# Second expert matrix in 2 MB transfers of 16 KB runs, with its activations transposed by every fourth column

### What does this kernel compute?

```python
def clamped_swiglu(h):
    x_glu, x_lin = h[..., ::2], h[..., 1::2]
    x_glu = jnp.minimum(x_glu, SWIGLU_LIMIT)
    x_lin = jnp.clip(x_lin, -SWIGLU_LIMIT, SWIGLU_LIMIT)
    return x_glu * jax.nn.sigmoid(SWIGLU_ALPHA * x_glu) * (x_lin + 1.0)
...
    def expert_block(args):
        xb, e = args
        hb = clamped_swiglu(xb @ w1[e] + b1[e])
        return hb @ w2[e] + b2[e]
```

### Which lines change?

The second matrix is loaded in two transfers of 2 MB, each filling two neighbouring slots; a partition gets four adjacent rows of 4 KB, one run of 16 KB. A table `PIECES` names the slot with which each transfer begins and how many slots it fills, and waits and semaphores follow it. So that one matmul finds the activations that belong to row 4p + i of the piece on partition p, the transposes take every fourth column of the activations, and the four column blocks of the first product are laid out so that each half of the partitions holds 512 neighbouring activations. The first loads of slots 8 and 9, and those of 10 and 11, become one each.

```diff
@@ -43,6 +43,8 @@
 SLOT = 2048
 NSLOT = 16
 CHUNKS = 12
+W1_ROWS, W2_ROWS = 2, 4
+PIECES = {**{c: W1_ROWS for c in range(0, 8, W1_ROWS)}, **{c: W2_ROWS // 2 for c in range(8, 12, W2_ROWS // 2)}}
 GROUP = 4
 TURNS = NE // GROUP
 NLIST = 32
@@ -338,8 +340,8 @@
         pos_ready = sem("onehot_ready")
         list_ready = sem("list_ready")
         pads_ready = sem("pads_ready")
-        ld = [sem(f"slot_loaded{s}") for s in range(NSLOT)]
-        pair_ld = [sem(f"slot_pair_loaded{s}") for s in range(NSLOT // 2)]
+        ld = {(s, w): sem(f"slots{s}_to_{s + w - 1}_loaded") for s, w in
+              sorted({(n % NSLOT, PIECES[n % CHUNKS]) for n in range(GROUP * CHUNKS) if n % CHUNKS in PIECES})}
         chunk_used = sem("chunk_used")
         t_full, t_free = sem("turn_full"), sem("turn_free")
         h_full, h_used = sem("hidden_full"), sem("hidden_used")
@@ -382,25 +384,29 @@
         def chunk_src(e, part):
 
             if part < 8:
-                src = expert_w1[0, ds(e, 1), P * part:P * part + 2 * P, :]
-                return src.rearrange("o (p k) n -> p (o k) n", k=2)
+                src = expert_w1[0, ds(e, 1), P * part:P * (part + W1_ROWS), :]
+                return src.rearrange("o (p k) n -> p (o k) n", k=W1_ROWS)
             m = part - 8
-            src = expert_w2[0, ds(e, 1), 2 * P * m:2 * P * (m + 1), :]
-            return src.rearrange("o (p k) n -> p (o k) n", k=2)
+            src = expert_w2[0, ds(e, 1), 2 * P * m:2 * P * m + W2_ROWS * P, :]
+            return src.rearrange("o (p k) n -> p (o k) n", k=W2_ROWS)
 
         def slot_dst(slot, part):
-            width = 2 if part < 8 else 1
-            return ring[:, slot * SLOT:(slot + width) * SLOT].rearrange("p (k n) -> p k n", k=2)
-
-        def paired(n):
-
-            return n % CHUNKS < 8
+            rows = W1_ROWS if part < 8 else W2_ROWS
+            return ring[:, slot * SLOT:(slot + PIECES[part]) * SLOT].rearrange("p (k n) -> p k n", k=rows)
+
+        def begins(n):
+
+            return n % CHUNKS in PIECES
+
+        def piece_of(c):
+
+            first_ = max(m for m in PIECES if m <= c % CHUNKS) - c % CHUNKS + c
+            return first_ % NSLOT, PIECES[first_ % CHUNKS]
 
         def loads_of(c):
 
-            if paired(c):
-                return pair_ld[c % NSLOT // 2], 2, sum(paired(m) for m in range(c % NSLOT // 2 * 2, c + 1, NSLOT))
-            return ld[c % NSLOT], 1, 1
+            same = [m for m in range(GROUP * CHUNKS) if begins(m) and piece_of(m) == piece_of(c)]
+            return ld[piece_of(c)], len(same), sum(m <= c for m in same)
 
         def take_parts(eng, t):
 
@@ -508,27 +514,27 @@
                 sp.dma_start(b2raw[32 * i:32 * i + 32, :], expert_b2[0]).then_inc(in_name["b2"], 16)
             sp.dma_start(g2b, norm2_g.partition_broadcast(P)).then_inc(in_name["g2b"], 16)
             first(6)
-            for c, g in ((8, "uh1"), (9, "uh3"), (4, "ua3"), (2, "ua3")):
+            for c, g in ((8, "uh3"), (4, "ua3"), (2, "ua3")):
                 wait_filled(sp, g)
                 first(c)
-            for c in (10, 11, 12, 14):
-                for s in (c, c + 1)[:2 if paired(c) else 1]:
+            for c in (10, 12, 14):
+                for s in range(c, c + PIECES[c % CHUNKS]):
                     wait_unit_used(sp, max(n for n in range(len(UNITS)) if s in (UNIT_RAW[n], UNIT_HI[n % 2])))
                 first(c)
 
             with sp.Fori(0, TURNS - 1) as it:
                 for c in range(GROUP * CHUNKS):
                     n = c + NSLOT
-                    if paired(n) and n % 2:
+                    if not begins(n):
                         continue
-                    last = c + paired(n)
+                    last = c + PIECES[n % CHUNKS] - 1
                     wait_used(it * GROUP + last // CHUNKS, it * (GROUP * 10) + 10 * (last // CHUNKS), last % CHUNKS)
                     sp.dma_start(slot_dst(n % NSLOT, n % CHUNKS),
                                  chunk_src(it * GROUP + n // CHUNKS, n % CHUNKS)).then_inc(loads_of(n % 48)[0], 16)
             for n in range((TURNS - 1) * GROUP * CHUNKS + NSLOT, NCH):
-                if paired(n) and n % 2:
+                if not begins(n):
                     continue
-                e, part = divmod(n - NSLOT + paired(n), CHUNKS)
+                e, part = divmod(n - NSLOT + PIECES[n % CHUNKS] - 1, CHUNKS)
                 wait_used(e, 10 * e, part)
                 sp.dma_start(slot_dst(n % NSLOT, n % CHUNKS), chunk_src(n // CHUNKS, n % CHUNKS)).then_inc(loads_of(n % 48)[0], 16)
 
@@ -538,7 +544,7 @@
                 with sp.Fori(0, n_over) as i:
                     e = sp.value_load(olist[0:1, ds(i, 1)], min_val=0, max_val=NE - 1)
                     sp.wait_ge(y_full, i + NE)
-                    for c in (0, 2, 4, 6, 8, 9, 10, 11):
+                    for c in PIECES:
                         sp.dma_start(slot_dst(c, c), chunk_src(e, c)).then_inc(loads_of(c)[0], 16)
             for t in range(TT):
                 for w in range(2):
@@ -881,8 +887,8 @@
                     kk = 4 * half + k
                     for t in range(2):
                         for a in range(3):
-                            first_col = kk // 2 * 2 * P + kk % 2
-                            mm = pe.matmul(bank[:, k * P:(k + 1) * P], parts[:, a, t, first_col:first_col + 2 * P - 1:2],
+                            first_col = kk // W1_ROWS * W1_ROWS * P + kk % W1_ROWS
+                            mm = pe.matmul(bank[:, k * P:(k + 1) * P], parts[:, a, t, first_col:first_col + W1_ROWS * (P - 1) + 1:W1_ROWS],
                                            sel[:, t, :], start=(t == 0 and a == 0), stop=(t == 1 and a == 2))
                 mm.then_inc(t_full, 1)
 
@@ -892,18 +898,18 @@
                 pe.wait_ge(h_used, count)
                 for b in range(2):
                     for h in range(2):
-                        c = 2 * b + h
+                        c = 2 * h + b
                         pe.matmul(hid[h * 64:(h + 1) * 64, b, :], selB[:, pos, :], b1p[:, c * 512:(c + 1) * 512],
                                   start=True, stop=False, skip_group_check=True)
                 pe.wait_ge(t_free, gathered)
                 for k in range(8):
                     slot = (c0 + k) % NSLOT
-                    if k % 2 == 0:
-                        pe.wait_ge(pair_ld[slot // 2], nth[k])
+                    if begins(k):
+                        pe.wait_ge(loads_of(c0 + k)[0], nth[k])
                     w = ring[:, slot * SLOT:(slot + 1) * SLOT]
                     for b in range(2):
                         for h in range(2):
-                            c = 2 * b + h
+                            c = 2 * h + b
                             mm = pe.matmul(hid[h * 64:(h + 1) * 64, b, :], cols[:, k, :], w[:, c * 512:(c + 1) * 512],
                                            start=False, stop=(k == 7), skip_group_check=True)
                     if k < 7:
@@ -914,7 +920,7 @@
                 pe.wait_ge(hact_ready, count)
                 pe.wait_ge(t_free, use)
                 for i in range(4):
-                    mm = pe.transpose(tbk[:, i * P:(i + 1) * P], hact[:, i // 2, (i % 2)::2], ident)
+                    mm = pe.transpose(tbk[:, i * P:(i + 1) * P], hact.rearrange("p b n -> p (b n)")[:, i::4], ident)
                 mm.then_inc(t_full, 1)
 
             def second(pos, odd, c0, nth, count, turned):
@@ -927,12 +933,12 @@
                 pe.wait_ge(t_free, turned)
                 for m in range(4):
                     slot = (c0 + 8 + m) % NSLOT
-                    pe.wait_ge(ld[slot], nth[8 + m])
+                    if begins(8 + m):
+                        pe.wait_ge(loads_of(c0 + 8 + m)[0], nth[8 + m])
                     w = ring[:, slot * SLOT:(slot + 1) * SLOT].rearrange("p (k n) -> p k n", k=2)
                     for kk in range(2):
                         f = 2 * m + kk
-                        b, half, r = f // 4, (f // 2) % 2, f % 2
-                        lhs = hT[:, 2 * b + r, half * 64:(half + 1) * 64]
+                        lhs = hT[:, f % 4, f // 4 * 64:(f // 4 + 1) * 64]
                         for h in range(2):
                             wd = h ^ odd
                             mm = pe.matmul(ybk[h * 64:(h + 1) * 64, :], lhs, w[:, kk, wd * 512:(wd + 1) * 512],
```

### Where does the old version spend its time?

The page is one execution under the profiler, slowest core; times in us unless marked ns, Lnnn a source line. Parts: engine busy times, 40 slices in busy tenths (PEclk is TensorE's granted clock), DMA queues, the critical chain, the costliest instruction groups (busy, mean ns, idle before and its releaser), DMA issues.

```text
span 1203.1 us, 14544 instructions
## 1 busy us (share of the span) xinstructions
PE 1074.7 (89%) x5828; PEld 515.0 (43%) x5829; DVE 366.9 (30%) x667; ACT 186.3 (15%) x273; POOL 63.3 (5%) x30
## 2 busy tenths in 40 slices
PE   6978999968998999899989988998998899989987
PEld 5755879844333333333333333333333333333333
DVE  6898754762212121212121212121121212121212
ACT  5422533341001000100100010001000100010000
POOL 0554000310000000000000000000000000000000
PEclk9998999989999999999999999999999999999999
DMA  8430629857999999999999999999999999999995
GB/s 282 140 97 4 192 89 308 312 215 288 426 427 425 426 426 427 427 426 427 426 425 427 426 425 427 426 426 427 427 426 427 426 426 426 426 427 427 427 426 219
DMA packets 61811, 436.39 MB, mean 363 GB/s; under 512 B 6408, under 2 KB 24025, under 8 KB 28857
## 3 DMA queue, kind: packets, MB, share of 16 engines
q1 hardware_dynamic: 60696, 433.09, 87.6%
q10 hardware_dynamic: 1090, 2.96, 0.8%
HBM read 434.98 MB, written 1.05 MB: 362 GB/s over the span
## 4 chain that ended last, share of the span: by engine, by line
PE 63%; DMA 20%; DVE 11%; ACT 4%; issue 2%; DVEq 0%; SPq 0%; ACTq 0%
PE ps L907 27%; DMA ring<-in_expert_w 19%; PE ps L938 15%; PE ps L960 3%; PE ps L885 3%; ACT shared L1215 3%; PE ps L598 2%; PE ps L600 2%; PE ps L599 2%; PE ps L917 2%; DVE ring L1377 1%; PE ps L896 1%; DVE shared L1600 1%; DVE slot_parts L424 1%; DMA ring<-in_w_in 1%
## 5 line engine op out<-in xcount | busy, mean ns | idle before, releaser
L907 PE MATMUL ps<-ring,shared 128*64 128x512 f32 x2048 | 449.5, 593 | 17.4 <-DMA ring<-in_expert_w 17.4
L907 PEld LDWEIGHTS ps<-ring,shared 128*64 128x64 f32 x2048 | 146.4, 137 | 302.2 <-issue 258.7
L938 PE MATMUL ps<-ring,shared 128*64 128x512 f32 x1024 | 231.8, 606 | 11.5 <-ACT shared L1215 11.5
L1600 DVE TENSOR_SCALAR shared<-ps 128x512 f32<-128x512 f32 x32 | 22.1, 692 | 426.2 <-PE ps L907 426.2
L938 PEld LDWEIGHTS ps<-ring,shared 128*64 128x64 f32 x1024 | 72.4, 139 | 152.1 <-issue 136.9
L1225 ACT ACTIVATE shared<-shared 128x512 f32<-128x512 f32 x32 | 20.2, 630 | 754.7 <-DVE shared L1600 754.7
L1613 DVE COPY shared<-ps 64x512 f32<-64x512 f32 x32 | 21.8, 683 | 319.4 <-PE ps L938 319.4
L960 PE MATMUL ps<-shared 128*128 128x512 f32 x128 | 59.2, 605 | 12.5 <-DVE shared L1614 12.5
L598 PE MATMUL ps<-u_parts,slot_parts 128*128 128x256 f32 x224 | 66.2, 296 | 2.4 <-DVE slot_parts L424 1.1
L885 PE MATMUL ps<-sel,shared 128*128 128x128 bf16 x816 | 52.6, 222 | 17.5 <-ACT shared L1215 16.2
L600 PE MATMUL ps<-u_parts,slot_parts 128*128 128x256 f32 x224 | 65.1, 290 | 0.0
(11 more groups left out here) (248 smaller groups left out, 842.6 us busy)
## 6 DMA issues: line engine op xcount, KB each, us to landing
ring<-in_expert_w SPq DMA_DIRECT2D x128, 2048.0 KB, 28.4
ring<-in_expert_w SPq DMA_DIRECT2D x128, 1024.0 KB, 31.2
ring<-in_w_in SPq DMA_DIRECT2D x17, 1024.0 KB, 5.6
ring<-in_w_out SPq DMA_DIRECT2D x4, 1024.0 KB, 8.6
ring<-in_w_hyena_up SPq DMA_DIRECT2D x2, 1024.0 KB, 6.5
ring<-in_w_attn_up SPq DMA_DIRECT2D x4, 512.0 KB, 11.9
xh<-in_x SPq DMA_DIRECT2D x2, 512.0 KB, 3.7
out<-xh SPq DMA_DIRECT2D x4, 256.0 KB, 2.4
```

Of the source, the lines that this page charges most:

```text
L907: mm = pe.matmul(hid[h * 64:(h + 1) * 64, b, :], cols[:, k, :], w[:, c * 512:(c + 1) * 512], start=False, stop=(k == 7), skip_group_check= ...
L938: mm = pe.matmul(ybk[h * 64:(h + 1) * 64, :], lhs, w[:, kk, wd * 512:(wd + 1) * 512], start=False, stop=(f == 7), skip_group_check=True)
L1600: v.tensor_scalar(glu, hid[:, :, 0::2], LIMIT, None, ALU.min).then_inc(glu_ready, 1)
```

### How fast was the old version?

| what | value |
|---|---|
| time, median of 3 runs | 1206.63 us (1205.93 to 1207.84) |
| profiled execution, its own time | 1204.93 us |
| span of the profiled execution | 1203.1 us |
| TensorE matmuls, busy | 1074.7 us (89%) |
| VectorE, busy | 366.9 us (30%) |
| ScalarE, busy | 186.3 us (15%) |
| moved by DMA | 436.39 MB, 61811 packets, mean 363 GB/s |
| granted TensorE clock, mean | 0.983 |
| expert weights, 2 MB transfers | 128, median 28.4 us from issue to landing |
| expert weights, 1 MB transfers | 128, median 31.2 us from issue to landing |

### Did it help?

New time over old: 0.9965, so close to no change.

| | before | after |
|---|---|---|
| time, median of 20 runs each | 1208.43 us | 1204.46 us |
| ratio to the kernel before | | 0.9965, 95% interval 0.9955 to 0.9974 |
| span of the profiled execution | 1203.1 us | 1199.9 us |
| packets in all | 61811 | 52594 |

The change makes the kernel faster by 0.35%, which is 4.2 us (0.0035 x 1208.4).

What follows compares the result with a forecast made beforehand. The prediction took the transfers to bound the kernel: 0.15 us for each of 31 experts, 4.7 us, off 1206.6 us, with a little less gain assumed, gave 1202.4 us, range 1200.3 to 1206.5 us.

Steps and rivals of the forecast that it cites:

- the transfers bound the kernel: From the twelfth slice on, transfers set the pace at 425 to 428 GB/s; TensorE still waits for first-matrix slot pairs.
- The price per expert: Second matrix's transfers: 9.94 us per expert against 9.79 us at the first matrix's pace, so 0.15 us to be had.
- The sum: Gain on the second matrix over 31 experts, all but the first, whose load precedes the steady stretch: 4.7 us.
- this tail: After the last first-matrix pair landed: second matrix first read 9.4 us later, its matmuls take 7.11 us, length kept.
- The forecast time: Whole kernel: 1206.6 - 4.7 with a little less gain, 1202.4 us; chance of faster 0.72.
- the later completion of a 2 MB piece: Second matrix: piece complete one 1 MB transfer later than its first half was, yet last expert's first piece waits 4.5 us.
- the merged early loads: At the kernel's start: they end before the routing does, so they add nothing to the path.
- the strided transposes: Activation transposes with a stride of four elements: may cost TensorE a little, which has slack in every expert; no size given.
- The way to a slower kernel: TensorE's part of an expert grows, slots free later, transfers pause 0.2 us per expert beyond the gain: 1209.5 us; slower 0.05.

### Why was the prediction right?

The main cause, outright: while the experts run, the transfers set the pace, and each packet costs its DMA engine 9 to 10 ns beside its bytes. Whether that time arises in the engine or where a run is fetched from memory, the runs do not separate. Runs of 16 KB instead of 8 KB take 16 packets per engine away from every expert. That shortens an expert from 29.51 to 29.37 us, and over the stretch from the first expert's first matmul to the last landing of the first matrix the time fell from 903.1 to 898.9 us, which is the measured gain (ratio 0.9965).

- That the transfers bound the kernel, and that TensorE's slack is not what counts, held: the 16 DMA engines were busy all the time in the experts, at 426 GB/s before and 428 GB/s after. The prediction took TensorE to wait for pairs of the first matrix from the twelfth of the 40 slices of the span on. In fact no matmul waited for a transfer of the experts' weights before 700.9 us, and until then TensorE needed 28.08 us per expert, 1.43 us less than the transfers; only later can the pace of the transfers be read from its waits. The rates of the slices before the change were 425 to 427 GB/s, where the prediction read 425 to 428.
- The price per expert was read off the landings before the change: the second matrix took 9.94 us where the pace of the first matrix would give 9.79 us, so 0.15 us were to be had. It measured 0.14 us (29.51 - 29.37). The prediction left open whether half the packets or half the transfers give it. The packets do: with the 2 MB transfers kept and the runs put back to 8 KB, an expert took 29.53 us and the time had ratio 1.0007 (0.9995 to 1.002) to the kernel before. With the first matrix put into 8 KB runs and the second kept at 16 KB, an expert took 29.665 us, and the ratio was 1.0029 (1.0015 to 1.0043).
- The sum was 0.15 x 31 = 4.7 us, and 4.2 us came. Two terms were a little too large. The 0.15 us was 0.14 us. And the count took the second matrix of the last expert in, which nobody waits for: the last landing that TensorE waited for is that of its first matrix, and 9.4 us pass before the second is read. With 30 experts and 0.14 us the sum is 4.2 us. The prediction had this tail in its text, but not in its count. It rounded the gain down to 4.2 us, but only because 0.15 us is a difference of small intervals; that the rounded figure met the measured one is luck.
- The forecast time, 1202.4 us, is 2.1 us below the measured 1204.5 us. Most of that is the start of the sum: it began at 1206.6 us, the median of 3 runs, and over 20 runs the kernel before took 1208.4 us.
- That the later completion of a 2 MB piece stays off the path held: the second matrix began 9.39 us after the last landing, as before, and its 32 matmuls took 7.11 us, as before.
- That the merged early loads stay off the path is not contradicted, but not shown either: the matmuls of the first expert began at 275.41 us against 275.01 us. In the routing just ahead of them 16 matmuls took 3.36 us instead of 2.29 us, while the granted clock was 0.82 on average instead of 0.99, that is partly at the lower of its two levels (1.2 and 2.4 GHz); this alone is more than the 0.4 us. One trace of each kernel does not tell what brought the clock down there, and executions of the kernel before scatter from 1205.7 to 1210.8 us.
- That the strided transposes may cost TensorE a little came to 1 ns of 283 each. The way to a slower kernel, in which slots come free later and the transfers pause, did not occur: the steady slices all show 427 GB/s and more. Its time of 1209.5 us does not follow from its own terms: a pause of 0.2 us in each of 31 experts beyond the gain is 6.2 us, which gives 1212.8 us from the 1206.6 us of before, or 1208.1 us from the 1201.9 us of the full gain.

The Trainium skill, "DMA: Bandwidth & Descriptors", section "Where 436 GB/s comes from", puts the ceiling of the 16 ports through which DMA reaches the on-chip memory at 435.2 GB/s. An estimate by it: a 2 MB transfer with 16 KB runs gives every engine 8 packets in 4.893 us (428.6 GB/s); without 8 x 9.2 ns it would be 4.819 us, or 435.1 GB/s. By this estimate the packets account for the whole distance to that ceiling. The Trainium skill, "DMA: Bandwidth & Descriptors", section "Why small descriptors are slow (HBM only)", has a fixed cost of some 3 cycles per packet on the bus inside an engine, and 32 bytes of descriptor metadata for each DMA operation. By the 850 MHz and the 256 bits of a port in "Where 436 GB/s comes from", an estimate of the two is 3.5 and 1.2 ns, 4.7 ns in all. The measured 9 to 10 ns are more than that.

### What carries over to other kernels?

Where a kernel is bound by its loads, read from the waits at what spacing equal pieces land, and compare the spacing of pieces of different form, late in the trace, where the engine that reads them has used up the lead of its buffers: that prices the form before anything is built, here to 0.01 us per expert. Longer contiguous runs per partition still pay between 8 and 16 KB (9.94 against 9.80 us for 4 MB, 1.4%), at some 9 ns per packet saved and engine; the rows of a matrix can be dealt to the partitions in any way, as long as the other operand is transposed or gathered to match, which here was free. What shorter transfers can still give ends at the reader's own pace, here 28.08 us per expert against the 29.37 us of the transfers. Count only those transfers whose landing is waited for: what lands behind the last wait gives nothing.

### What did the runs show of the hardware?

- A transfer over 64 partitions moves 223 GB/s where one over 128 moves 430 GB/s, with all 16 engines recorded as busy in both. A 16 KB packet took 1221 ns in the median in the first case and 614 ns in the second. Splitting only the second matrix that way made the kernel 1.42 times as long, more than the 1.22 of half a rate on that matrix, because packets of the first matrix became slow too.
- The number of transfers had no price that shows: 2 MB against 1 MB, both with 8 KB runs, gave 29.53 against 29.51 us per expert.
- In the record of single packets those of 16 KB last 614 ns in the median and those of 8 KB 313 ns, that is 12 ns more for two than for one of twice the size. The pace gives 9 to 10 ns. The records add up to 100.9% of the engines' time in a steady stretch before the change, so they overlap a little, and the pace is the better measure.
